# The convolution's first linear: rests of the rounded slabs on GpSimd, and the depthwise taps divided by whole tiles

### What does this kernel compute?

```python
def conv_module(h, w1, b1, dw, dw_b, norm_g, w2):
    y = h @ w1 + b1                                  # 1024 -> 2048
    a, gt = jnp.split(y, 2, axis=-1)
    y = a * jax.nn.sigmoid(gt)
    y = lax.conv_general_dilated(
        y, dw[:, None, :].astype(y.dtype), window_strides=(1,),
        padding=[(CONV_WIDTH // 2, CONV_WIDTH // 2)],   # CONV_WIDTH = 31
        dimension_numbers=('NWC', 'WIO', 'NWC'),
        feature_group_count=D_MODEL) + dw_b
    y = jax.nn.silu(layer_norm(y, norm_g))
    return y @ w2
```

### What was edited?

GpSimd makes the rests of all eight slabs of the convolution's first linear; those of slab 0 come before its two memsets. They count on a semaphore of their own, on which TensorE and the loads of the ring wait where a piece belongs to GpSimd. VectorE leaves these pieces out and makes 4, 4, 3 and 4 taps in the places where it made 2, 3, 2 and 3, and it makes tile 5 whole; TensorE keeps tiles 6 and 7. The pieces of the second linear's first slab, which fall into the same loop, stay with VectorE.

```diff
--- before.py
+++ after.py
@@ -215,6 +215,7 @@
         self.norm_tiles, self.rstd, self.gains = self.new("norm_tiles", NORM_TILES), self.new("rstd", 2 * T), self.new("gains", 4 * 16)
         self.first_free = self.top
         self.order, self.rounded, self.unrounded, self.cut, self.fetched = [], [], {}, {}, 0
+        self.of_pool = set()
         self.hi_at = self.lo_at = 0
 
     def place(self, name, words, where, dt=F32):
@@ -303,7 +304,7 @@
     for s, (w, j) in enumerate(k.order):
         if s >= RING:
             if s - RING in place:
-                sp.wait_ge(m.sem("piece_lo"), PARTS * (place[s - RING] + 1))
+                sp.wait_ge(*lo_done(k, PARTS * place[s - RING] + PARTS - 1))
             else:
                 sp.wait_ge(*m.at(k.unrounded[s - RING]))
         sp.dma_start(k.ring[s % RING][:, 0:w.size], k.dram[w.name][w.row0 + j, :, :]).then_inc(*m.up(f"slot_full{s % RING}", by=16))
@@ -317,6 +318,21 @@
 
     s = k.rounded[p // PARTS]
     return k.order[s][0].words(k.cut.get(s, range(PARTS))[p % PARTS])
+
+
+def lo_done(k, p):
+
+    pooled = p // PARTS in k.of_pool
+    n = sum((q // PARTS in k.of_pool) == pooled for q in range(p + 1))
+    return k.m.sem("piece_lo_pool" if pooled else "piece_lo"), n
+
+
+def pool_piece(k, p):
+
+    s, (lo, hi) = k.rounded[p // PARTS], words_of(k, p)
+    k.pool.wait_ge(k.m.sem("piece_hi"), p + 1)
+    k.pool.tensor_tensor(k.piece_lo[p % PIECES][:, 0:hi - lo], k.ring[s % RING][:, lo:hi],
+                         k.piece_hi[p % PIECES][:, 0:hi - lo].bitcast(F32), ALU.subtract).then_inc(*k.m.up("piece_lo_pool"))
 
 
 def act_piece(k, upto):
@@ -349,6 +365,9 @@
     dve, m = k.dve, k.m
     while k.lo_at < min(upto + 1, PARTS * len(k.rounded)):
         p, s = k.lo_at, k.rounded[k.lo_at // PARTS]
+        if p // PARTS in k.of_pool:
+            k.lo_at += 1
+            continue
         lo, hi = words_of(k, p)
         dve.wait_ge(m.sem("piece_hi"), p + 1)
         dve.tensor_tensor(k.piece_lo[p % PIECES][:, 0:hi - lo], k.ring[s % RING][:, lo:hi],
@@ -412,7 +431,7 @@
     by = 2 if j == 0 and L.by_tiles else 1
     for part in range(0, PARTS, by):
         p = PARTS * (L.first + j) + part
-        pe.wait_ge(m.sem("piece_lo"), p + by)
+        pe.wait_ge(*lo_done(k, p + by - 1))
         if part == 0 and j % L.halves == 0:
             r = j // L.halves
             if r == 0:
@@ -2200,7 +2219,7 @@
 
 
     DIAG = 6
-    TAPS_BETWEEN = (2, 3, 2, 3)
+    TAPS_BETWEEN = (4, 4, 3, 4)
 
     def __init__(self, k, R):
         self.k, self.R = k, R
@@ -2215,13 +2234,14 @@
                               squared=lambda ts: tiles(R[:, :], T).rearrange("p (t s) n -> p t s n", s=2)[:, ts.start:ts.stop, 1, :], bank=6, sq_n=T)
         self.C1 = Linear(k, "cv.c1", M_C1, feature(self.hm, w2), w2, out_by="dve", ready=self.mod.ready, freed=["fd1.done"])
         acc = of_tiles(self.acc, w2)
-        written = [[f"cv.acc{c}"] for c in range(5)] + [["cv.acc_v", "cv.acc_p"], ["cv.out0"], ["cv.out1"]]
+        written = [[f"cv.acc{c}"] for c in range(5)] + [["cv.acc_v"], ["cv.out0"], ["cv.out1"]]
+        k.of_pool.update(range(self.C1.first, self.C1.first + M_C1.slabs))
         self.norm = Norm(k, "cv.n", w2, EPS6, self.hm, acc, lambda t, s: k.vv("conv_norm", t, 1), None, centre=True,
                          groups=[(range(t, t + 1), *written[t]) for t in (0, 1, 2, 3, 4, 6, 7, 5)], dst=acc, silu=True, squared=lambda ts: tiles(acc(ts), w2))
         self.C2 = Gated(k, "cv.c2", M_C2, feature(self.hm, w2), R, self.tmp, 0, 2, ready=self.norm.ready, freed=["cv.c1.out7"])
 
-        self.of_dve = [(c, 0, 2) for c in range(5)] + [(5, 0, 1)]
-        self.of_pe = [(6, 0, 2), (7, 0, 2), (5, 1, 1)]
+        self.of_dve = [(c, 0, 2) for c in range(6)]
+        self.of_pe = [(6, 0, 2), (7, 0, 2)]
 
     def tap(self, t, c):
         o = VOFF["conv_dw"][0] + t * 8 + c
@@ -2282,9 +2302,14 @@
 
     def pool(self):
         k, m, pool = self.k, self.k.m, self.k.pool
+        pieces = range(PARTS * self.C1.first, PARTS * (self.C1.first + M_C1.slabs))
+        for p in pieces[:PARTS]:
+            pool_piece(k, p)
         after(k, pool, "fd1.done", "fd1.multiplied")
         pool.memset(self.yp3[:, :, 0:PAD], 0.0)
         pool.memset(self.yp3[:, :, PAD + T:], 0.0).then_inc(*m.up("conv_pool", "cv.pads"))
+        for p in pieces[PARTS:]:
+            pool_piece(k, p)
 
     def dve_taps(self):
```

### What did one profiled run look like?

The page is one execution under the profiler, slowest core; times in us unless marked ns, Lnnn a source line. Parts: engine busy times, 40 slices in busy tenths (PEclk is TensorE's granted clock), DMA queues, the critical chain, the costliest instruction groups (busy, mean ns, idle before and its releaser), DMA issues.

```text
span 2662.3 us, 39208 instructions
## 1 busy us (share of the span) xinstructions
PE 2424.7 (91%) x16572; PEld 2153.5 (81%) x16572; DVE 1462.2 (55%) x2489; ACT 1149.9 (43%) x2158; POOL 78.4 (3%) x56
## 2 busy tenths in 40 slices
PE   8987999899899897989997997899999899777999
PEld 8976888788899896979996755687787689767999
DVE  7776554455565554546647995533333522535665
ACT  5552222446455554545544353432232423434554
POOL 0012222000000000000000000000000000000000
PEclk9998999999999997999998997999999999988999
DMA  6423445444254451434441200222222222403444
GB/s 245 148 82 118 176 175 181 168 159 143 95 188 153 159 184 50 160 126 146 171 169 70 96 0 32 76 83 87 95 81 100 97 95 96 158 0 115 161 171 140
DMA packets 49311, 329.38 MB, mean 124 GB/s; under 512 B 5360, under 2 KB 6512, under 8 KB 15344
## 3 DMA queue, kind: packets, MB, share of 16 engines
q1 hardware_dynamic: 46944, 320.19, 33.9%
q10 hardware_dynamic: 2192, 6.69, 0.7%
HBM read 325.80 MB, written 1.05 MB: 123 GB/s over the span
## 4 chain that ended last, share of the span: by engine, by line
PE 81%; DVE 12%; ACT 5%; issue 1%; DMA 0%; SPq 0%; ACTq 0%; DVEq 0%
PE psum L366 63%; DVE conv L2302 3%; PE psum L1497 2%; PE psum L924 2%; PE psum L1152 2%; PE psum L1141 2%; PE psum L1149 2%; DVE piece_lo L354 1%; PE psum L2392 1%; ACT piece_hi L332 1%; DVE rstd L1585 1%; DVE norm_tiles L1595 1%; PE psum L1488 1%; PE psum L1696 1%; PE psum L930 1%
## 5 line engine op out<-in xcount | busy, mean ns | idle before, releaser
L354 DVE TENSOR_TENSOR piece_lo<-ring,piece_hi 128x512 fp32r<-128x512 f32 (+1 forms) x1100 | 712.9, 652 | 815.6 <-ACT piece_hi L332 804.1
L332 ACT ACTIVATE piece_hi<-ring 128x512 fp32r<-128x512 f32 (+1 forms) x1100 | 654.2, 599 | 919.5 <-PE psum L366 909.9
L366 PE MATMUL psum<-modulated_hi,piece_hi 128*128 128x512 f32 (+1 forms) x1152 | 399.5, 347 | 40.3 <-DVE modulated_lo L1621 26.5
L366 PE MATMUL psum<-x_hi,piece_hi 128*128 128x256 f32 x1392 | 401.2, 288 | 27.6 <-DVE piece_lo L354 14.2
L366 PE MATMUL psum<-x_lo,piece_hi 128*128 128x256 f32 x1392 | 397.0, 285 | 0.0
L366 PE MATMUL psum<-modulated_lo,piece_hi 128*128 128x512 f32 (+1 forms) x1152 | 396.9, 345 | 0.0
L366 PE MATMUL psum<-x_hi,piece_lo 128*128 128x256 f32 x1392 | 396.9, 285 | 0.0
L366 PE MATMUL psum<-modulated_hi,piece_lo 128*128 128x512 f32 (+1 forms) x1152 | 396.6, 344 | 0.0
L366 PEld LDWEIGHTS psum<-x_hi,piece_hi 128*128 128x128 f32 x1392 | 269.5, 194 | 32.8 <-DVE piece_lo L354 16.5
L366 PEld LDWEIGHTS psum<-modulated_hi,piece_hi 128*128 128x128 f32 x1152 | 220.4, 191 | 74.3 <-issue 40.7
L366 PEld LDWEIGHTS psum<-x_lo,piece_hi 128*128 128x128 f32 x1392 | 269.6, 194 | 0.7 <-issue 0.5
(11 more groups left out here) (393 smaller groups left out, 3779.3 us busy)
## 6 DMA issues: line engine op xcount, KB each, us to landing
ring<-in_w_ada SPq DMA_DIRECT2D x48, 1024.0 KB, 4.8
ring<-in_w SPq DMA_DIRECT2D x44, 1024.0 KB, 4.8
ring<-in_gu SPq DMA_DIRECT2D x44, 1024.0 KB, 4.8
ring<-in_w_ret SPq DMA_DIRECT2D x24, 1024.0 KB, 4.8
ring<-in_w_in SPq DMA_DIRECT2D x23, 1024.0 KB, 4.8
ring<-in_w SPq DMA_DIRECT2D x32, 704.0 KB, 4.0
ring<-in_down SPq DMA_DIRECT2D x32, 704.0 KB, 4.0
ring<-in_w_kv SPq DMA_DIRECT2D x16, 1024.0 KB, 4.8
```

The costliest lines, as they stand in the source:

```text
L332: act.activation(k.piece_hi[p % PIECES][:, 0:hi - lo], k.ring[s % RING][:, lo:hi], ACT.Copy).then_inc(*m.up("piece_hi"))
L354: dve.tensor_tensor(k.piece_lo[p % PIECES][:, 0:hi - lo], k.ring[s % RING][:, lo:hi], k.piece_hi[p % PIECES][:, 0:hi - lo].bitcast(F32), A ...
L366: ins = pe.matmul(out, l, r, start=start and q == 0, stop=stop and q == 2)
```

### What were the times without the change?

| | before |
|---|---|
| time, median of 3 runs | 2661.6 us (2660.42 to 2666.8) |
| the profiled execution: its time, its span | 2663.8 us, 2662.3 us |
| busy share of the span: PE, DVE, ACT, POOL | 91%, 55%, 43%, 3% |
| chain that ended last: PE, DVE, ACT | 81%, 12%, 5% |
| taps of VectorE (L2302) on that chain | 3% of the span |
| 1460 to 1480 us (first linear): PE, DVE, ACT busy | 20.00, 19.32, 5.93 us |
| 1540 to 1560 us (taps only): PE, DVE, ACT busy | 20.00, 19.15, 9.76 us |
| first gated tile and last gated tile start | 1446.3 us, 1522.7 us |
| TensorE's last tap, VectorE's last tap start | 1589.6 us, 1605.1 us |
| TensorE idle before tile 5's mean (L1488), waiting for VectorE's L2302 | 9.65 us |
| granted clock, 1440 to 1580 us | 1.00 |
| granted clock, 1600 to 1620 us, 1620 to 1640 us | 0.62, 0.74 |

### What did the forecast say?

The prediction took VectorE's queue in the first linear to bound the stage: -16.5 us rests, -3 waits, +8 wider taps, +24 GpSimd interference, +12.5 in all, with about -1 and +1 at the first slabs; forecast 2674 us, range 2660 to 2690.

### Did it help?

The kernel needs nearly the same time, 0.5% more.

| | before | after |
|---|---|---|
| median of 5 runs each | 2663.76 us (2660.42 to 2666.8) | 2677.78 us (2672.3 to 2678.49) |
| ratio, 95% interval | | 1.005 (1.0036 to 1.0063) |
| span of the profiled execution | 2662.3 us | 2676.4 us |
| GpSimd busy | 78.4 us | 123.8 us |
| VectorE's taps (L2302, now L2327) on the chain that ended last | 3% | 6% |

The kernel became 14.0 us slower. The stage shows all of it: from the start of VectorE's last residual update but one (`x<-x,psum`, 1394.41 us before, 1391.40 after) to the second linear's first matmul (1626.39 before, 1637.31 after) it took 231.98 us before and 245.91 after, 13.9 more. The parts with unchanged code cancel out: what lies ahead of the stage was 3.0 us shorter in the execution after, what lies behind it 3.2 us longer (1035.9 and 1039.1 us).

What follows compares the result with a forecast made beforehand.

Steps and rivals of the forecast that it cites:

- VectorE sets the end of the stage: First linear: VectorE's queue sets the stage's end; TensorE, done near 1590 us, waits 9.65 us for its last tap.
- VectorE saves 16.5 us of rests and 3 us of waits: First linear: VectorE loses 24 rests of slabs 2 to 7 at 0.69 us, and about 3 us waiting for ScalarE's rounding.
- Full-width taps add 8 us: VectorE in the first linear: 31 half-width taps grow to full width, 0.485 to 0.75 us each, +8 us.
- Each GpSimd operation costs VectorE about 1.0 us, 24 us in all: Beside VectorE's taps: each GpSimd operation costs VectorE about 1.0 us, so 24 rests add 24 us.
- The first slab's rests leave the path before the residual, -1 us: Before the residual: the first slab's rests leave the path, about -1 us.
- The second slab's rests collide with the normalization, +1 us: At the normalization: the second slab's rests on GpSimd collide with it, about +1 us.
- TensorE waits for banks, and that time doesn't come back: First linear: VectorE needs some 16 us a slab, TensorE 11; TensorE waits for gated tiles to free banks, irrecoverably.
- The sum: Whole change: -16.5 - 3 + 8 + 24 = +12.5 us; the first and second slabs' effects are about -1 and +1 us.
- about 11 saved: VectorE's queue if GpSimd's subtractions hardly disturb the taps: 11 us saved, 2651 us; chance of faster by over 0.3% 0.12.

### Why was the prediction right?

The forecast was 2674 us (2660 to 2690), slower, with a chance of 0.76 for slower by over 0.3%; measured were 2677.78, 14.0 above before (0.5%, interval 0.36 to 0.63%). The main cause of the loss: each of GpSimd's subtractions, which read SBUF, holds up one operation of VectorE, nearly always a tap, 22.7 us in all, more than the rests were worth that VectorE gave up. The taps' stretch below is the time from the first gated tile to TensorE's mean of tile 5: 159.35 us before, 173.88 after.

- *VectorE sets the end of the stage.* Right in every run. TensorE waited for VectorE's last tap 9.65 us before, 15.8 us after, 13.4 us with the new division of the taps alone and 13.1 us with the rests alone moved to GpSimd.
- *VectorE saves 16.5 us of rests and 3 us of waits.* Right in kind, too high in size. In the taps' stretch VectorE made 28 rests before and 4 after, and 24 x 0.687 = 16.5 us. But a rest overlaps its neighbours: in the kernel before, one started at 1496.93 us while the tap in front of it ran until 1497.01, and the tap behind it started at 1497.53, before the rest had ended. VectorE's operations in the stretch add up to 155.5 us within 150.6 us of busy time before, and to 169.9 within 167.8 after. So 2.7 us of overlap went with the rests, and they were worth 13.8 us of the queue, 0.58 us each. The waits for ScalarE's rounding are gone; VectorE's idle time in the stretch fell from 8.7 to 6.1 us, by 2.6.
- *Full-width taps add 8 us.* Right, 8.2 us. The division of the taps alone made the taps' stretch 4.0 us longer: 8.2 us of wider taps, less 3.3 us of waits that had been idle time and 0.8 us of more overlap.
- *Each GpSimd operation costs VectorE about 1.0 us, 24 us in all.* Right in mechanism, 5% high in size. The same 180 taps take 135.2 us with the rests on VectorE and 157.2 us with the rests on GpSimd, and six first taps 3.3 and 4.0: 22.7 us for 24 rests. With 24 subtractions that nobody waits for, put beside the kernel before, VectorE's operations took 22.8 us longer, 0.95 us for each, and the taps' stretch became 18.9 us longer (waits that had been idle time absorbed about 3) and the kernel 16.8 us slower. With 72 memsets of the same total length the kernel was as before (ratio 0.9992, interval 0.9982 to 1.0002).
- *The first slab's rests leave the path before the residual, -1 us.* Right: between VectorE's last two residual updates 8.69 us passed before (1394.41 to 1403.10) and 7.42 after (1391.40 to 1398.82).
- *The second slab's rests collide with the normalization, +1 us.* Not seen. GpSimd's first rest of that slab started at 1435.68 us, when VectorE's last operation of the normalization had 0.3 us to run, and VectorE's operations there were as long as before. The way from the last residual update to the first gated tile was 1.0 us longer (44.1 against 43.2 us), but at a granted clock of 0.74 between 1400 and 1440 us against 0.83; with the rests alone moved it was 0.9 us shorter, at 0.83. That the clock made the difference was not tested.
- *TensorE waits for banks, and that time doesn't come back.* The waits are there, 13.8 us, and so are the 16 us a slab (110.1 us for seven slabs, 15.7 each; 10.9 before). But they have no weight of their own. TensorE has only tiles 6 and 7 to make afterwards, and was done 15.8 us before VectorE. VectorE never waited for TensorE or ScalarE between the first gated tile and its last tap, so the loss is its own queue.
- *The sum.* It came to -16.5 - 3 + 8 + 24 = +12.5 us for the taps' stretch. The trace has -13.8 - 2.6 + 8.2 + 22.7 = +14.5. The rests' overlap is the term that was left out; that the price of GpSimd's operations was put 1.3 us too high hides half of it. So the sum came closer than its terms. Without GpSimd's price the measured terms give -8.2 us, where the prediction had about 11 saved; no run shows that case by itself. Of the 3.8 us between 2674 and 2677.78, 2.2 are the start: three runs had given 2661.6 us for the kernel before, five give 2663.76.

The two halves of the change don't add up to the whole: with the division alone the taps' stretch grew by 4.0 us, with the rests alone by 4.8 (1440.64 to 1604.77), with both by 14.5. Of the 5.7 us between, 3.3 are idle time that each half takes up by itself and that is there only once; 1.5 are taps, which lost 22.0 us with both and 20.5 with the rests alone; 0.8 are overlap, which the division alone adds while the rests stay on VectorE.

The Trainium skill, page "SBUF — State Buffer", section "Who interferes with whom", says that a VectorE instruction with two SBUF inputs contends with a GpSimd instruction that reads SBUF, not with one that only writes it. By the same page of the Trainium skill, section "SBUF: two separate sides", the one that starts first has the shared ports for its whole instruction and the other blocks fully. The runs agree: 22.8 us for 24 reading subtractions, none for 72 memsets, and long taps that end 0.55 us after GpSimd's operation, instead of running at half speed. Only the order is not quite clean: two of the long taps are recorded as starting 0.02 us before GpSimd's operation, and were held all the same.

### What carries over to other kernels?

Moving an operation of duration d from a full VectorE to GpSimd pays only if d is longer than what it then costs VectorE's other operations: here an operation of 0.69 us, worth 0.58 us of the queue, was given away and 0.95 us came back (22.7 us for 24), for every piece moved beside the taps. Look first at what the busy engine reads at that moment: with two SBUF operands on both sides the two engines took turns. What paid here was the move where VectorE had little to do: the first slab's rests, 1.3 us gained. To find such a price before building, look in the trace for one shape of VectorE's with two durations, and see what GpSimd does beside the long one.

### What did the runs show of the hardware?

The long operations aren't slow, they are held: in the kernel after, each of the 23 long taps ends 0.55 us after GpSimd's operation does, whether it began 0.02 us before it or 0.71 us after. GpSimd is held too: its rest takes 1.26 to 1.31 us when it meets no tap or only the end of one, and 1.83 us when the tap that already runs has 0.68 us to go.

What VectorE reads matters too. The gated tile (L2348) is made by a scalar_tensor_tensor of the same size, but one of its two operands lies in PSUM. With the rests alone moved to GpSimd, three of these operations fell whole or nearly whole inside a GpSimd rest, and each took its usual 0.75 us. One of them, and the GpSimd rest around it:

```profile
1488.69 0.75 DVE L2348 SCALAR_TENSOR_TENSOR glu_padded<-psum,vectors,sig 128x512 f32<-128x512 f32 x1
```

```profile
1488.47 1.46 POOL L334 TENSOR_TENSOR piece_lo<-ring,piece_hi 128x512 fp32r<-128x512 f32 x1 [1.03 <-ACT piece_hi L348]
```

VectorE's tensor_scalar with one tensor operand, the first tap of a tile, was held as well: 542 ns in the kernel before, 897 in the mean beside the idle subtractions on GpSimd that nothing waits for, up to 1255 in the kernel after. It isn't only operations with two tensor operands that meet GpSimd. The Trainium skill, page "SBUF — State Buffer", section "Who interferes with whom", says that tensor_scalar can enter a mode that uses both of VectorE's ports and then contends. The traces speak for it without proving it: from 128x256 to 128x512 this operation grew from 407 to 542 ns and the tap from 485 to 750, so it goes through a column in half the time, and when held it ends 0.28 us after GpSimd's operation, half of the tap's 0.55.

TensorE's granted clock fell in the linear of the kernel after, and not with the division alone, where TensorE also waited. Windows of 20 us, after (PE busy, PEld, DVE, ACT, POOL, clock, DMA):

```profile
1460.00:1480.00 20.00, 13.68 (x58) 10.49 (x57) 19.50 (x19) 4.32 (x7) 8.67 (x6) 0.98 0.28 101
1480.00:1500.00 20.00, 19.39 (x71) 15.19 (x72) 19.40 (x21) 3.74 (x6) 7.03 (x5) 0.85 0.15 49
```

and with the division alone:

```profile
1480.00:1500.00 20.00, 17.06 (x70) 12.27 (x68) 19.43 (x28) 3.73 (x6) 0.00 (x0) 1.00 0.15 52
```

In the kernel after, TensorE stood idle for 6.3 of 20 us, in few long waits (up to 5.7 us for a gated tile), before the clock went to 0.85; with the division alone its waits were short (1.2 us at most). It cost nothing here, since VectorE was behind anyway and waited for no matmul in the linear.
